# Holding a small TensorE stage until a second one is ready, in the attention of two layers

## The edit

Each small stage of ten kinds first passes through `gathered`. If the last thing put to TensorE in the plan was a piece of a unit, or TensorE is free, the stage waits until a second stage is held too, or until another small stage has been put and TensorE is still at it, or until 1.4 us of the plan's time have gone by (a piece of a unit takes 0.71 or 0.76 us there). Then it is put as before. Nothing is computed otherwise; only the order of the instructions on the engines can differ, and which of the eight PSUM banks a stage has.

```diff
+GATHER = """
+tokens_turn forget_turn gla_alpha gla_k_turn gla_u gla_o no_sum fox_scores fox_turn fox_out
+""".split()
+HOLD = 1.4
...
 class Plan:
...
+        self.held, self.among = 0, False
...
         assert (name, *which) not in self.rank, (name, which)
+        if engine == "PE":
+            self.among = name != "unit"
         signal = SHARED.get(name, name)
...
+    def gathered(self):
+
+        self.held += 1
+        latest = self.now + HOLD
+        self.at(latest, None)
+        if not self.among or self.free.get("PE", 0.0) <= self.now:
+            yield lambda: self.held > 1 or self.now >= latest - 1e-6 or (self.among and self.free.get("PE", 0.0) > self.now)
+        self.held -= 1
+
     def do(self, name, *which, tile=None):
 
+        if name in GATHER:
+            yield from self.gathered()
         yield self.put(name, *which, tile=tile)
         return self.rank[(name, *which)]
```

## The program it belongs to

```python
for i in range(DEPTH_2):                                  # 2 layers
    xn = rms_norm(h, attn_norm[i])
    gq, gk, gv, gr, glr, fq, fk, fv, ff = jnp.split(xn @ w_in[i], cuts, axis=-1)
    log_a = jax.nn.log_sigmoid(glr @ w_alpha_up[i] + b_alpha[i]) / GLA_TAU
    o_gla = gla_chunk_causal(gq * GLA_DK ** -0.5, gk, gv, log_a)      # 4 heads, 5 chunks
    o_gla = rms_norm(o_gla, gla_norm[i]) * jax.nn.silu(gr)
    log_f = jax.nn.log_sigmoid(ff + b_forget[i])
    o_fox = forgetting_attention(fq, fk, fv, log_f)                    # 8 heads of 64
    o_fox = rms_norm(o_fox, fox_norm[i])
    h = h + jnp.concatenate([o_gla, o_fox], axis=-1) @ w_out[i]
    h = h + conv_ffn(rms_norm(h, ffn_norm[i]), w_up[i], conv_w[i], conv_b[i], w_down[i])
return rms_norm(h, final_norm)[:, N_META:]
```

## Where the time went without the edit

| | |
|---|---|
| time, median of 3 runs | 1365.06 us (1363.9 to 1367.59) |
| time of the profiled execution | 1366.58 us |
| its span | 1364.8 us |
| TensorE (PE) busy | 1312.9 us, 96% |
| weight load (PEld) busy | 1255.5 us, 92% |
| VectorE (DVE) busy | 924.4 us, 68% |
| ScalarE (ACT) busy | 782.1 us, 57% |
| GpSimd (POOL) busy | 502.0 us, 37% |
| chain that ended last | PE 84%, POOL 7%, DVE 5% |
| small work of TensorE from 726 to 752 us | 8 visits between pieces of units |

### Profiler output for the unedited kernel

How to read it: one execution, slowest core, us unless ns; L and a number is a source line. 1 busy time by engine, 2 the same in 40 slices (tenths; PEclk the granted TensorE clock), 3 DMA queues, 4 the chain that set the end, 5 groups by cost and what they waited for, 6 DMA issues and landing times.

```text
span 1364.8 us, 27661 instructions
## 1 busy us (share of the span) xinstructions
PE 1312.9 (96%) x11272; PEld 1255.5 (92%) x11272; DVE 924.4 (68%) x1536; ACT 782.1 (57%) x1460; POOL 502.0 (37%) x521
## 2 busy tenths in 40 slices
PE   6898999999999799999899999999999999999997
PEld 6898888888999799999887989999999898999997
DVE  6886685866466797767784458667578445876765
ACT  2554655644564565645667567546468656764643
POOL 0699999892032241302125031304042403140403
PEclk9899999999999999999989999999999999999999
DMA  9766544452555256665413345555554243566551
GB/s 384 260 225 225 188 160 133 152 159 79 170 185 175 89 171 212 187 180 155 148 51 105 125 137 164 178 172 181 153 177 146 85 132 102 178 191 187 182 164 58
DMA packets 63502, 221.92 MB, mean 163 GB/s; under 512 B 7904, under 2 KB 10000, under 8 KB 62352
## 3 DMA queue, kind: packets, MB, share of 16 engines
q1 hardware_dynamic: 63376, 220.15, 50.6%
HBM read 219.06 MB, written 1.05 MB: 161 GB/s over the span
## 4 chain that ended last, share of the span: by engine, by line
PE 84%; POOL 7%; DVE 5%; ACT 1%; DMA 1%; SPq 1%; issue 1%; DVEq 0%; POOLq 0%; ACTq 0%
PE bank L1443 81%; POOL w_ada_late L2774 3%; PE bank L1446 2%; POOL arena L2776 2%; DVE weights_lo L2222 2%; DVE arena L2230 1%; SPq L1391 1%; POOL arena L2811 1%; DMA arena<-in_w_early 1%; DMA w_ada_late<-in_w_late 0%; ACT arena L1806 0%; DVE residual L2230 0%; POOL arena L2772 0%; DVE residual L2222 0%; DVE small L2686 0%
## 5 line engine op out<-in xcount | busy, mean ns | idle before, releaser
L2222 DVE TENSOR_TENSOR weights_lo<-raw_weights,weights_hi 128x1024 fp32r<-128x1024 f32 (+1 forms) x367 | 456.8, 1248 | 233.6 <-ACT weights_hi L1812 233.2
L1812 ACT CAST weights_hi<-raw_weights 128x1024 fp32r<-128x1024 f32 (+1 forms) x367 | 378.5, 1033 | 373.4 <-PE bank L1443 363.9
L1443 PE MATMUL bank<-hin_hi,weights_hi 128*128 128x256 f32 (+2 forms) x1576 | 469.0, 298 | 9.7 <-POOL hin_lo L2741 4.4
L1443 PE MATMUL bank<-hin_hi,weights_lo 128*128 128x256 f32 (+2 forms) x1576 | 452.6, 287 | 0.0
L1443 PE MATMUL bank<-hin_lo,weights_hi 128*128 128x256 f32 (+2 forms) x1576 | 451.5, 286 | 0.0
L1443 PE MATMUL bank<-u_hi,weights_hi 128*128 128x256 f32 (+3 forms) x1312 | 379.6, 289 | 9.5 <-POOL u_lo L2741 6.4
L1443 PE MATMUL bank<-u_lo,weights_hi 128*128 128x256 f32 (+3 forms) x1312 | 373.2, 284 | 0.0
L1443 PE MATMUL bank<-u_hi,weights_lo 128*128 128x256 f32 (+3 forms) x1312 | 373.1, 284 | 0.0
L1443 PEld LDWEIGHTS bank<-hin_hi,weights_hi 128*128 128x128 f32 x1576 | 302.8, 192 | 20.1 <-issue 10.7
L1443 PEld LDWEIGHTS bank<-hin_lo,weights_hi 128*128 128x128 f32 x1576 | 302.9, 192 | 1.2 <-issue 0.5
L1443 PEld LDWEIGHTS bank<-hin_hi,weights_lo 128*128 128x128 f32 x1576 | 302.6, 192 | 0.0
(11 more groups left out here) (148 smaller groups left out, 1077.7 us busy)
## 6 DMA issues: line engine op xcount, KB each, us to landing
raw_weights<-in_weights SPq DMA_DIRECT2D x343, 512.0 KB, 3.7
w_ada_late<-in_w_late SPq DMA_DIRECT2D x32, 512.0 KB, 3.8
raw_weights<-in_weights SPq DMA_DIRECT2D x24, 384.0 KB, 3.0
arena<-in_w_early SPq DMA_DIRECT2D x8, 1024.0 KB, 11.6
arena<-in_bias SPq DMA_DIRECT2D x8, 256.0 KB, 3.6
residual<-in_x SPq DMA_DIRECT2D x1, 1024.0 KB, 13.9
out_x<-residual SPq DMA_DIRECT2D x8, 128.0 KB, 2.0
constants<-in_consts SPq DMA_DIRECT2D x1, 952.0 KB, 15.5
```

The source lines that it names most:

```text
L1443: return e.matmul(dst, left, right, start=start, stop=stop, skip_group_check=skip)
L1812: e.copy(unit_hi(i), unit_raw(i)).then_inc(S["split_hi"], 1)
L2222: return e.tensor_tensor(dst, a, b, op)
```

## Expected

The prediction took TensorE to bound the kernel around each layer's attention. From 1365.06 us it took 3.0 us off for joined visits and added 0.5 us for delay at the attention's end: 1362.6 us, range 1356.5 to 1368.5 us.

## Timing with the edit

About level: a run takes 0.28% more time than it did.

The change makes the kernel slower: 1368.86 us (1367.46 to 1372.0, 13 runs) against 1365.06 us (1361.99 to 1369.61, 13 runs), a ratio of 1.0028 with a 95% interval of 1.0017 to 1.0039. The forecast was 1362.6 us, and its range ended at 1368.5 us.

A forecast was written before the change was run, and what follows sets the result against it.

The forecast's parts named there:

- TensorE bounds the kernel there: In the 120 us around each layer's attention, TensorE is busy 113.18 and 117.96 us, ScalarE next with 75.86 and 77.99.
- its own stream is all that can get shorter: Around each layer's attention, TensorE idles at most 6.8 and 2.0 us, so holding gains only by shortening TensorE's instruction stream.
- The first term: Around both layers' attention, holding joins 10 visits to small work a layer: 20 x 0.15 = 3.0 us off.
- the second term: At the attention's end, holds can delay tiles the output projection waits for, mostly filled by units: 0.5 us for both layers.
- loses only what it adds to idle time: Around each layer's attention, holding a stage costs only added TensorE idle time, which before is at most 6.8 and 2.0 us.
- The strongest rival of the prediction: At both attention ends, unfilled holds cost 4 x 1.4 - 1.2 = 4.4 us a layer: 1370.9 us; slower by over 0.3%: 0.16.

## Looking back

### Why the prediction was wrong

The main cause of the slower kernel is that the last linear-attention outputs and their norm sums are held as well. With those two kinds of stage left out of the hold the kernel took 1362.3 us, 0.35% less than the kernel before; with them held it takes 0.2 to 0.3% more. The condition is worth 7.8 us: 3.7 us at the end of layer 0's attention and 4.1 us at the end of layer 1's.

Point by point:

- That TensorE bounds the kernel there, and that fewer visits to small work make its stream shorter, was right: with the other stages alone held the kernel is faster. That its own stream is all that can get shorter was not quite so: of 3.2 us saved in layer 0, 1.0 us was idle time that went.
- The first term, 20 visits fewer at 0.15 us, 3.0 us off, was about right. The change has 17 fewer (32 to 25 in layer 0, 37 to 27 in layer 1), and without the hold on the last chain there are 13 fewer (to 27 and 29). At equal work that kernel is 3.2 us shorter in layer 0 and 0.7 us in layer 1 than the second trace of the kernel before. Without the change in idle time (1.0 us less in layer 0, 0.5 us more in layer 1) that is 3.4 us, 0.26 us a visit on average, but 0.4 us for each of five visits in layer 0 and 0.15 us for each of eight in layer 1. What makes the two layers differ is open.
- The step that failed is the second term: "units are left to fill most of that; I put 0.5 us on it for both layers". It measured 7.8 us, some fifteen times as much. Too little is left there to fill with. In layer 0 the first two norm sums stand right ahead of the last two outputs, where without the hold pieces of the projection stand between them, and the last norm sum stands behind five such pieces instead of one. The next piece needs the very chain that is held. The wait of 1.2 us for u_lo, the last tiles of the projection's input, in the trace before was the sign that the path already ran through that chain with nothing to cover it; it was read as a small cost, and not as a stretch where each us of hold is a us of time.
- With it failed the statement that a hold "loses only what it adds to idle time". The granted clock falls at such waits too: from 1.00 to 0.93 over the 25 us behind layer 0's attention, and from 0.94 or 1.00 to 0.89 over 30 us in layer 1, in both traces of the change.
- The strongest rival of the prediction, holds that reach the output projection unfilled at 4.4 us a layer, is in the main what happened: 3.7 and 4.1 us. The chance of slower by over 0.3% was put at 0.16; the measured 0.28% lies just short of that and above the stated range. That the rival's size came so near is in part luck. It took the old wait of 1.2 us off as if it were slack, though the wait for u_lo stays and grows to 1.8 us. It counted four holds of 1.4 us, where the chain grew through the order: a cast of the third head's tile stood on ScalarE behind a root of the fourth head, which waited 1.95 us for TensorE; the last norm sum followed the third after 3.99 us, and without the hold after 0.95 us. And it had nothing for the clock.
- How much of it is the clock was measured: with useless products in the waits the clock stayed at 1.00, and the two ends were 1.8 us shorter than in the change (1.5 to 2.3 us by the medians). The other 5.8 us are the longer chain: in layer 0 it took 10.72 us with the waits filled and 7.92 us without the hold, for the same work.
- The hold on the last chain alone made the kernel only 0.14% slower (1368.51 us), and not 7.8 us. At equal work its two ends lose 4.9 us against the kernel before, where those of the change lose 7.5 us, since it lacks the waits of 0.72 us and two of the three half-clock stretches, and ahead of them it saves 1.3 us that the other holds save as well. That leaves 3.6 us, and the ratio shows 1.9 us (up to 3.3 us by its interval); the rest is open. Which of the two kinds, outputs or norm sums, does the harm was not tried.

### What to carry to other kernels

To gather small stages so that TensorE changes over less often pays where other work is left to take their place: a visit saved was worth 0.15 us in one layer and 0.4 us in the other. Leave out every chain that the next stage waits for; here a wait of 1.2 us in the trace before marked it. In a plan with a fixed order on each engine a stage that is moved on one engine also moves whatever stands behind its consumers on the others, so count the other heads' work in as well.

### What the runs showed of the hardware

- At the end of each attention TensorE had small outputs of 16 to 64 columns, a wait of 0.72 us and one of 1.80 to 1.83 us, none longer, and the granted clock fell to a half (1.2 GHz) for 3.4 us at a time: a product of 272 columns took 0.23 us from start to start instead of 0.13 us. It did so at the same work in both traces of the change, and not at all when four products of constants filled two of the waits. The Trainium skill, "TensorE: Matmul & The Clock Gate", section "What's actually happening", says that a hardware block sets the clock "based on how busy the PE has been recently" and knows two levels. The fill agrees with it: more work, no fall.
- The clock was down from the wait of 0.72 us on in both layers and both traces of the change. With only the end held that wait was 0.06 and 0.10 us, and the clock did not fall there. Behind the long wait it is not so regular: it fell in layer 1 (1.82 us, and 1.83 us with only the end held) and not in layer 0 (1.80 and 1.81 us).
- The same program runs behind half-clock stretches at different places ahead of the change, which moved identical work by 3.3 us between two traces (663.4 and 666.7 us). Shares of a few us are to be read between points of equal work, and not from the span's start.
